# One feed-forward weight tile of each pair in three fp32r passes, with the memory of the split input reused

## The diff under test

The scope of x_split ends early in the list of allocations, and its 64 KB per partition are given to six more raw buffers (usable once the last key tile is used) and five pairs of high and low buffers; the split tiles take the home that is free first. From step 3 on the value tile of each up pair is split and multiplied in three fp32r passes of 130 columns; the gate tile stays whole. The up input is scaled by the norm once (h2n), is split once, and the convolution of these steps reads the sums in PSUM. Besides this, max(z, 0) of the first six stick-breaking heads moves to ScalarE, so that VectorE's running sum adds two operands; a piece of the key projection that was issued between two heads' products goes back to its place; and GpSimd fills the halo queries of a pair after splitting the next key tile.

```diff
@@ -40,13 +40,17 @@
 OWN0 = S - T
 PAIRS = H // 2
 W = 1024
-RAWS, LATE_RAWS, RING = 6, 2, 3
+RAWS, RING = 6, 3
 WARM = 20
 SB, FX = 0, 1
 UNITS = 2 * (H + 1)
 SB_HALO, FX_HALO = H, 2 * H + 1
 HALO_AT = 72
+RELU_HEADS = H - 2
 DOWN_LAG, TAIL_LEAD = 4, 8
+SPLIT_UP = 3
+X_RAWS = 6
+X_PAIRS = KT - X_RAWS // 2
 
 
 CG_MIX, CG_FFN, CB_GATE = 0, KT, 2 * KT
@@ -93,32 +97,35 @@
 ITEM_OF_X = {n: i for i, (kind, n) in enumerate(ITEMS) if kind == "x"}
 
 
+def split_up(c, f):
+
+    return c == 1 and f >= SPLIT_UP
+
+
 def whole(w):
 
-    return ORDER[w][0] in ("q", "gate", "branch", "out", "up")
-
-
-SPLIT = [w for w in range(NW) if not whole(w)]
-FIRST_DOWN = SPLIT.index(WIDX["down", 0])
-
-
-def slot_of(w):
-
-    if whole(w):
-        return None
-    n = SPLIT.index(w)
-    if n >= FIRST_DOWN:
-        late = (n - FIRST_DOWN) % (KT + RING)
-        return ("ring", (FIRST_DOWN + late - RING - 2) % RING) if late < RING else ("x", late - RING)
-    if RING <= n < RING + 2:
-        return ("keys", n - RING)
-    return ("ring", n if n < RING else (n - RING - 2) % RING)
-
-
-PREV = [max([u for u in range(w) if slot_of(u) and slot_of(u) == slot_of(w)], default=None) for w in range(NW)]
-
-
-LATE_ITEM = [ITEM_OF_W[WIDX["out", RAWS]], ITEM_OF_W[WIDX["up", 0, 0]] + RAWS + 1]
+    return ORDER[w][0] in ("q", "gate", "branch", "out") or ORDER[w][0] == "up" and not split_up(*ORDER[w][1:])
+
+
+
+
+HOME, HOME_FREE = {}, {}
+_free = [(None, ("ring", j)) for j in range(RING)] + [(None, ("keys", j)) for j in range(2)]
+for _w in (w for w in range(WIDX["branch", 0]) if not whole(w)):
+    HOME_FREE[_w], HOME[_w] = _free.pop(0)
+    if HOME[_w][0] == "ring":
+        _free.append((_w, HOME[_w]))
+_free += [(WIDX["k", 2 * PAIRS - 1], ("late", j)) for j in range(X_PAIRS)]
+for _w in (w for w in range(WIDX["branch", 0], NW) if not whole(w)):
+    _free.sort()
+    HOME_FREE[_w], HOME[_w] = _free.pop(0)
+    _free.append((_w, HOME[_w]))
+
+
+LATE_RAW = {}
+LATE_RAW.update({ITEM_OF_W[WIDX["gate", 11]] + j: (RAWS + j, WIDX["k", 2 * PAIRS - 1] + 1) for j in range(X_RAWS)})
+LATE_RAW[ITEM_OF_W[WIDX["up", 0, 0]]] = (RAWS + X_RAWS, WIDX["out", 0])
+LATE_RAW[ITEM_OF_W[WIDX["up", 0, 0]] + RAWS + X_RAWS + 1] = (RAWS + X_RAWS + 1, WIDX["up", 0, 0])
 LOAN_ITEM, LOAN_END = ITEM_OF_W[WIDX["v", FX, 0]], ITEM_OF_W[WIDX["gate", 14]]
 RAW, _free = [], list(range(RAWS))
 for _i in range(len(ITEMS)):
@@ -126,8 +133,8 @@
         LOAN = _free.pop(0)
     if _i == LOAN_END:
         _free.insert(0, LOAN)
-    if _i in LATE_ITEM:
-        _free.insert(0, RAWS + LATE_ITEM.index(_i))
+    if _i in LATE_RAW:
+        _free.insert(0, LATE_RAW[_i][0])
     RAW.append(_free.pop(0))
     _free.append(RAW[-1])
 RAW_PREV = [max([j for j in range(i) if RAW[j] == RAW[i]], default=None) for i in range(len(ITEMS))]
@@ -170,7 +177,6 @@
         ring_h = [sb(f"ring_h{j}", [P, W], F32R) for j in range(RING)]
         ring_l = [sb(f"ring_l{j}", [P, W], F32R) for j in range(RING)]
         x_scaled = sb("own_x_scaled", [P, KT, T])
-        xhl = sb("x_split", [P, KT, 2, S], F32R)
         v_t = sb("v_split", [P, TB * H * 2 * HD], F32R)
         v = v_t[:].rearrange("p (t h s d) -> p t h s d", t=TB, h=H, s=2)
         kk = sb("k_split", [P, 4, S], F32R)
@@ -219,11 +225,17 @@
         gates = [gates_by[m // 2][:, m % 2, :] for m in range(2 * KT)]
         mix = cum_t[:].rearrange("p (k t) -> p k t", k=KT)
         h2 = rms_t[:].rearrange("p (k t) -> p k t", k=KT)
+        h2n = x_scaled[:]
+        h2hl = q_t[:].rearrange("p (s k t) -> p s k t", s=2, k=KT)
         sq2 = [norm[:, T * j:T * j + T] for j in range(1, 4)]
         cum_halo = stage_t[0:2 * H, 0:S]
         act_t = v_t[:, 0:FT * 2 * P].rearrange("p (f s t) -> p f s t", f=FT, s=2)
         cum_buf = [raw[LOAN], cum]
-        raw += [o_t[:, 0:W], cum_t[:, 0:W]]
+        with nc.sbuf_tensor("x_split", [P, KT, 2, S], F32R) as xhl:
+            pass
+        raw += [sb(f"raw_x{j}", [P, W])[:] for j in range(X_RAWS)] + [o_t[:, 0:W], cum_t[:, 0:W]]
+        late_h = [sb(f"late_h{j}", [P, W], F32R) for j in range(X_PAIRS)]
+        late_l = [sb(f"late_l{j}", [P, W], F32R) for j in range(X_PAIRS)]
         x_own = prob_t[:, 0:KT * T].rearrange("p (k t) -> p k t", k=KT)
         x2 = prob_t[:, KT * T:2 * KT * T].rearrange("p (k t) -> p k t", k=KT)
         y_tmp = [stage_t[:, 2 * T * j:2 * T * (j + 1)].rearrange("p (b t) -> p b t", b=2) for j in range(4)]
@@ -246,7 +258,7 @@
         trio = [t[:].rearrange("p (b n) -> p b n", b=2) for t in (pj, sc[0], sc[1])]
         out_bank = [trio[j][:, b, :] for j in (2, 0, 1) for b in range(2)]
 
-        raw_in = [sem(f"raw_in{j}") for j in range(RAWS + LATE_RAWS)]
+        raw_in = [sem(f"raw_in{j}") for j in range(RAWS + X_RAWS + 2)]
         w_high, low_v, low_g, w_used = sem("w_high"), sem("low_v"), sem("low_g"), sem("w_used")
         cols_sem, mats_sem, masks_sem, pad_sem = sem("cols_in"), sem("mats_in"), sem("masks_in"), sem("pad_in")
         ones_set, eps_set, gq_set = sem("ones_set"), sem("eps_set"), sem("gq_set")
@@ -263,7 +275,8 @@
         k_half, k_staged, k_sq, k_norm, k_ln, k_inv, k_normed, k_high, k_low = (sem(n) for n in (
             "k_half", "k_staged", "k_sq", "k_norm", "k_ln", "k_inv", "k_normed", "k_high", "k_low"))
         scored, halo_scored, score_free = sem("scored"), sem("halo_scored"), sem("score_free")
-        absd, expd, lned, summed, scanned, sb_w = (sem(n) for n in ("absd", "expd", "lned", "summed", "scanned", "sb_w"))
+        absd, expd, lned, relued, summed, scanned, sb_w = (sem(n) for n in (
+            "absd", "expd", "lned", "relued", "summed", "scanned", "sb_w"))
         fx_exp, inv_den, fx_w = sem("fx_exp"), sem("inv_den"), sem("fx_w")
         turned, pt_high, pt_low, pv_used = sem("turned"), sem("pt_high"), sem("pt_low"), sem("pv_used")
         half_out, o_sum, o_done = sem("half_out"), sem("o_sum"), sem("o_done")
@@ -275,18 +288,19 @@
         x_own_in, x2_done, x2_sq, ss_added, ss2, r2_ln, r2_done = (sem(n) for n in (
             "x_own_in", "x2_done", "x2_sq", "ss_added", "ss2", "r2_ln", "r2_done"))
         h2_done, u_normed = sem("h2_done"), sem("u_normed")
+        h2n_done, h2n_high, h2n_low = sem("h2n_done"), sem("h2n_high"), sem("h2n_low")
         u_tap2, u_tap1, u_conv, u_silu, a_full, a_high, a_low = (sem(n) for n in (
             "u_tap2", "u_tap1", "u_conv", "u_silu", "a_full", "a_high", "a_low"))
         half_done, out_copied, stored = sem("half_done"), [sem("out_copied0"), sem("out_copied1")], [sem("stored0"), sem("stored1")]
 
         def parts(w):
 
-            kind, j = slot_of(w)
+            kind, j = HOME[w]
             if kind == "ring":
                 return ring_h[j][:], ring_l[j][:]
             if kind == "keys":
                 return kk[:, 2 * j, :], kk[:, 2 * j + 1, :]
-            return xhl[:, j, 0, :], xhl[:, j, 1, :]
+            return late_h[j][:], late_l[j][:]
 
         def low_done(i):
 
@@ -315,6 +329,10 @@
         def scores_of(a):
 
             return halo_z[(SB_HALO, FX_HALO).index(a)] if a in (SB_HALO, FX_HALO) else sc[a % 2][:]
+
+        def u_of(f):
+
+            return u_full[f % 2] if f < SPLIT_UP else trio[f % 3]
 
         def halo_picked():
 
@@ -352,9 +370,9 @@
                         sp.wait_ge(w_used, ITEMS[j][1] + 1)
                     if ITEMS[j][0] == "x":
                         sp.wait_ge(squared, ITEMS[j][1] + 1)
-                elif i >= RAWS:
-
-                    sp.wait_ge(w_used, WIDX["out", 0] if RAW[i] == RAWS else WIDX["up", 0, 0])
+                elif i in LATE_RAW:
+
+                    sp.wait_ge(w_used, LATE_RAW[i][1])
                 if i == LOAN_END:
 
                     sp.wait_ge(score_free, SB_HALO + H)
@@ -404,10 +422,8 @@
                     hi, lo = parts(w)
                     pool.wait_ge(w_high, HIGH_COUNT[i])
                     pool.tensor_tensor(lo, raw[RAW[i]], hi.bitcast(F32), ALU.subtract).then_inc(low_g, 1)
-                    if ORDER[w][0] == "k" and ORDER[w][1] < PAIRS:
+                    if ORDER[w][0] == "k":
                         halo_queries(ORDER[w][1] - 1)
-                    if ORDER[w] == ("k", PAIRS - 1):
-                        halo_queries(PAIRS - 1)
             for p in range(PAIRS, 2 * PAIRS):
                 halo_queries(p)
 
@@ -661,12 +677,9 @@
 
                 if p == 0:
                     pe.wait_ge(v_low, TB)
-                if p < 2:
-                    if p:
-                        pe.wait_ge(q_scaled, Q_AT[FX, 0] + 1)
-                    keys(p, 0, range(KT))
-                else:
-                    keys(p, 0, range(1, KT))
+                else:
+                    pe.wait_ge(q_scaled, Q_AT[FX, p - 1] + 1)
+                keys(p, 0, range(KT))
                 if p == 0:
                     pe.wait_ge(f_summed, 2)
 
@@ -690,14 +703,13 @@
                     score(u)
                     if p and not n:
                         score_halo(p - 1)
```

(68 more changed lines are left out.)

## The computation

```python
h = rms_norm(x, g_mix); proj = h @ w_in            # q, k, v of two attentions, gates
y_sb = stick_breaking_attention(q_sb, k_sb, v_sb) @ w_o_sb
y_fx = forgetting_attention(rms_norm(q_fx), rms_norm(k_fx), v_fx, log_f) @ w_o_fox
x = x + (gates[0] * y_sb + gates[1] * y_fx) @ w_out
h = rms_norm(x, g_ffn)
u = causal_depthwise_conv(h @ w_up, conv_w, conv_b)  # width 3, D_FF = 2816, gate half and value half
x = x + (silu(u_gate) * u_val) @ w_down
```

## Baseline

| | |
|---|---|
| time, median of 3 runs | 471.19 us (469.43 to 471.46) |
| the profiled execution: time, span of its slowest core | 471.07 us, 469.3 us |
| busy over the span: TensorE, its weight loads | 97%, 86% |
| busy over the span: VectorE, ScalarE, GpSimd | 60%, 51%, 6% |
| DMA share and rate in 280-300, 300-330, 330-370 us | 0.36, 0.54, 0.97; 121, 182, 315 GB/s |
| TensorE busy of 40 us in 80-120 and in 120-160 us (stick-breaking heads) | 39.58, 36.82 us |
| VectorE scaling of one up pair, 128 x 260 | 0.42 us |

### Its profile

How to read it: one execution, slowest core, us unless ns; L and a number is a source line. 1 busy time by engine, 2 the same in 40 slices (tenths; PEclk the granted TensorE clock), 3 DMA queues, 4 the chain that set the end, 5 groups by cost and what they waited for, 6 DMA issues and landing times.

```text
span 469.3 us, 7664 instructions; the slowest of 8 cores (463.8 to 469.3 us)
## 1 busy us (share of the span) xinstructions
PE 455.5 (97%) x2998; PEld 402.8 (86%) x2998; DVE 282.0 (60%) x503; ACT 240.6 (51%) x410; POOL 26.7 (6%) x31
## 2 busy tenths in 40 slices
PE   5999999999998999999999999999999999999996
PEld 5788769887886888899988888898999999999994
DVE  1691415798988694834257584772422667666675
ACT  2890435579687586623163644556034445445453
POOL 0100000220201053000000000000000000000000
PEclk9799999999999899999999999999999999999999
DMA  7883002061101122113005162465899999999991
GB/s 228 253 245 119 2 0 91 0 228 45 60 31 46 45 90 80 57 46 135 1 36 186 48 178 91 148 219 172 272 304 327 307 315 323 305 328 328 306 306 46
DMA packets 21763, 74.45 MB, mean 159 GB/s; under 512 B 2352, under 2 KB 3776, under 8 KB 21728
## 3 DMA queue, kind: packets, MB, share of 16 engines
q1 hardware_dynamic: 19360, 68.91, 45.5%
q10 hardware_dynamic: 2368, 5.06, 3.2%
HBM read 73.40 MB, written 0.56 MB: 158 GB/s over the span
## 4 chain that ended last, share of the span: by engine, by line
PE 81%; DVE 7%; ACT 4%; DMA 3%; POOL 2%; issue 1%; SPq 0%; DVEq 0%; ACTq 0%; POOLq 0%
PE project L424 15%; PE scores L424 15%; PE turn_and_values L848 5%; PE project L461 4%; PE project L463 4%; PE project L462 4%; PE project L429 3%; PE project L430 3%; PE project L431 3%; PE turn_and_values L549 3%; PE scores L429 2%; PE scores L431 2%; PE scores L430 2%; PE scores L535 2%; DVE prob L1348 2%; DMA raw<-in_wall 2%
## 5 line engine op out<-in xcount | busy, mean ns | idle before, releaser
L461 PE MATMUL project<-x_split,ring_h 128*128 128x512 f32 x112 | 45.9, 410 | 2.9 <-POOL ring_l L406 2.9
L463 PE MATMUL project<-x_split,ring_l 128*128 128x512 f32 x112 | 44.0, 393 | 0.0
L462 PE MATMUL project<-x_split,ring_h 128*128 128x512 f32 x112 | 43.9, 392 | 0.0
L424 PEld LDWEIGHTS project<-own_x_scaled,raw 128*128 128x128 f32 x336 | 39.4, 190 | 2.9 <-DVE prob L1439 1.7
L424 PE MATMUL project<-own_x_scaled,raw 128*128 128x130 f32 x336 | 40.9, 276 | 0.0
L424 PEld LDWEIGHTS scores<-token_scale,raw 128*128 128x128 f32 x336 | 39.2, 190 | 0.7
L424 PE MATMUL scores<-token_scale,raw 128*128 128x130 f32 x336 | 39.7, 274 | 0.0
L1235 ACT ACTIVATE prob<-stage,cols 128x128 f32<-128x128 f32 x44 | 19.3, 486 | 29.3 <-DVE stage L1641 29.3
L429 PE MATMUL project<-ring_h,x_split 128*128 128x256 f32 (+1 forms) x112 | 33.3, 297 | 0.2 <-POOL ring_l L406 0.2
L431 PE MATMUL project<-ring_h,x_split 128*128 128x256 f32 (+1 forms) x112 | 32.9, 294 | 0.0
L430 PE MATMUL project<-ring_l,x_split 128*128 128x256 f32 (+1 forms) x112 | 32.9, 294 | 0.0
(11 more groups left out here) (253 smaller groups left out, 1034.4 us busy)
## 6 DMA issues: line engine op xcount, KB each, us to landing
raw<-in_wall SPq DMA_DIRECT2D x105, 512.0 KB, 6.2
attn_out<-in_wall SPq DMA_DIRECT2D x9, 512.0 KB, 6.3
raw<-in_xt SPq DMA_DIRECT2D x8, 512.0 KB, 5.0
cum<-in_wall SPq DMA_DIRECT2D x8, 512.0 KB, 6.1
raw<-neg_cum_forget ACTq DMA_DIRECT2D x4, 512.0 KB, 4.9
cum<-neg_cum_forget ACTq DMA_DIRECT2D x4, 512.0 KB, 5.4
prob<-in_xt ACTq DMA_DIRECT2D x1, 520.0 KB, 4.5
out<-attn_out ACTq DMA_DIRECT2D x1, 256.0 KB, 2.4
```

What stands on the lines that cost most here:

```text
L424: mm = pe.matmul(o[:, 0:T], raw[RAW[i]][:, kt * P:(kt + 1) * P], moving[:, kt, :], start=kt == first, stop=kt == last)
L461: pe.matmul(pjb[c], hi[:, kt, :], xh, start=kt == 0, stop=False)
L462: pe.matmul(pjb[c], hi[:, kt, :], xl, start=False, stop=False)
L463: mm = pe.matmul(pjb[c], lo[:, kt, :], xh, start=False, stop=kt == KT - 1)
```

## A guess before measuring

The prediction took TensorE, never idle, to bound the feed-forward steps, with DMA busy too (share 0.99). From 471.2 us it took 6.5 for the value tile and 1 for the stick-breaking part: 464 us, range 457 to 473.

## Measured

New time over old: 1.0239, so slower.

The changed kernel takes 481.59 us (median of 4 runs, 480.76 to 481.94) against 470.31 us before: ratio 1.0239, 95% interval 1.0202 to 1.0276. It is 11.3 us slower.

A forecast was written before the change was run, and what follows sets the result against it.

The forecast's parts named there:

- the price of an fp32r matmul of 130 columns: Value tile of the feed-forward steps: next matmul 0.06 us later, tile 1.4 to 1.45 us instead of 1.75, saving 6 to 7 us.
- The rival that the prediction named: Value tile: weight loads pace the matmuls at 0.11 us, tile 2.6 us, 16 us lost, about 486 us; slower 0.18.
- TensorE bounds the steps: Feed-forward steps: TensorE never idles, 40.00 of 40 us, with DMA share 0.99; one step lasts 4.96 us.
- VectorE was put at 4.1 of some 4.6 us in a step: Feed-forward steps: VectorE gains a 1.23 us split, loses the 0.42 us scaling, from about 3.3 us; tight but under.
- that lead: Six new raw buffers let DMA run ahead by 3.1 MB, about 10 us, covering the 6 to 7 us saved.
- the stick-breaking part: New GpSimd and key projection order removes most of a 2.9 us wait; 1 us counted, the next wait may take the rest.

## Review

### Why the prediction was wrong

**The main cause.** Splitting the value tile replaced 16 float32 matmul records by 24 fp32r matmuls, each with a load of 128 weight columns of its own. With such a load the starts lie 0.11 us apart in both forms (1.75 us over 16, 2.72 over 24): a matmul of 130 columns is too short to hide its load, so the tile takes 2.72 us instead of 1.75. Over 19 steps that is 17 us or more. With the value tile alone put back to float32 and the rest of the change kept, the kernel took 464.77 us, 0.9908 (0.9872 to 0.9945) of the 469.31 us before. With the matmuls moving 64 columns instead of 130 the starts stayed 0.11 us apart (479.44 us); with 64 instead of 128 weight columns loaded they came 0.063 us apart (460.16 us).

**The step that failed** is the price of an fp32r matmul of 130 columns. The prediction took it as 0.06 us from one gap in the trace of before, that between the single 128-column matmul that ends each score and the matmul behind it, and had the tile at 1.4 to 1.45 us, a gain of 6 to 7 us over 19 steps; it measured 2.72 us, a loss of 17. One gap is not a rate. The kernel after has the same sequence, and its timeline shows what the gap hid, first the matmuls and then their weight loads:

```profile
294.97 0.40 PE L518 MATMUL scores<-k_split,q_split 128*128 128x512 f32 x1
295.20 0.22 PE L520 MATMUL scores<-maskr,identr 128*128 128x128 f32 x1
295.26 0.45 PE L517 MATMUL scores<-k_split,q_split 128*128 128x512 f32 x1
295.55 0.40 PE L518 MATMUL scores<-k_split,q_split 128*128 128x512 f32 x1
295.79 0.40 PE L517 MATMUL scores<-k_split,q_split 128*128 128x512 f32 x1
```

```profile
294.97 0.19 PEld L520 LDWEIGHTS scores<-maskr,identr 128*128 128x128 f32 x1
295.21 0.19 PEld L517 LDWEIGHTS scores<-k_split,q_split 128*128 128x128 f32 x1
295.32 0.19 PEld L518 LDWEIGHTS scores<-k_split,q_split 128*128 128x128 f32 x1
295.56 0.19 PEld L517 LDWEIGHTS scores<-k_split,q_split 128*128 128x128 f32 x1
```

The weights of the short matmul (L520) were loaded while the 512-column matmul ahead of it ran, for 0.23 us. The load for the next one (L517) could begin only at 295.21, when the short one started. That next matmul has a start 0.06 us later, but its record is 0.05 us longer than others of its kind (0.45 against 0.40) and its successor follows 0.29 us behind instead of 0.23. The load behind its own starts 0.11 us after it (295.32), while the others start 0.23 us apart. The missing 0.05 us were paid one instruction later.

**The same could be read from long streams.** Matmuls of 256 columns stood in the kernel already, and here is their timeline in the kernel after:

```profile
203.10 0.28 PE L446 MATMUL project<-ring_l,x_split 128*128 128x256 f32 x1
203.21 0.28 PE L447 MATMUL project<-ring_h,x_split 128*128 128x256 f32 x1
203.33 0.28 PE L445 MATMUL project<-ring_h,x_split 128*128 128x256 f32 x1
203.45 0.28 PE L446 MATMUL project<-ring_l,x_split 128*128 128x256 f32 x1
```

They start 0.12 us apart (203.10 to 203.45 over 3), the 130-column ones 0.11, the 64-column ones 0.11: below some 256 columns a matmul with 128 weight columns gets no cheaper. The trace of before had these 256-column matmuls too, and one kind of stream as short as the new one, eight float32 transposes of 128 columns with 128 weight columns:

```profile
147.22 1.04 PE L535 MATMUL scores<-mats,prob 128*128 128x128 f32 x8
```

A record takes 0.27 us, so the eight start (1.04 - 0.27) / 7 = 0.11 us apart, not 0.06. They are transposes and not fp32r, so they do not settle the price, but nothing in a stream spoke for 0.06; the chance of 0.18 for a slower kernel was too small.

**The rival that the prediction named was the right one.** It said that the stream could be paced by its loads at 0.11 us, with 2.6 us for the tile and 16 us lost; measured were 2.72 us and 17.3. Its total of 486 us came out 4 us too high, mostly because the rest of the change gained 4.5 us where 1 was counted.

The Trainium skill's page "TensorE: Matmul & The Clock Gate" gives a weight load, in its section "LDWEIGHTS (loading the stationary operand)", as the number of weight columns divided by 1.2, in ns; the estimate by it is 107 ns for 128 columns and 53 for 64. The measured paces of 0.11 and 0.063 us agree with it, the second with a little more on top. The same page's section "Back-to-back issue gap" says about 81 ns from one matmul to the next at 128 columns in a stream with loads; here it was 0.11 us with fp32r at 130 columns, and the measurement decides.

**What was right.** TensorE bounds the steps: after the change it waited for nothing in them, and before only 1.0 us, for VectorE's activations, in the last down tiles. VectorE was put at 4.1 of some 4.6 us in a step, and it measured 4.1 us without delaying TensorE. The new buffers let DMA run ahead: its share from 300 to 330 us rose from 0.54 to 0.96. What that lead is worth was not run alone. With the value tile whole again and the new buffers kept, the step is 4.97 us, about what DMA needs for three tiles (1.57 MB at 319 GB/s, 4.9 us), and the steps as a whole fell by 1.2 us (110.8 to 109.6), of which 1.0 us is that wait for the activations. With 64 weight columns loaded the step fell to 4.74 us, and TensorE still waited for nothing in the steps; how much of that the lead did, no run shows.

**What was too small.** For the stick-breaking part 1 us was counted, since another wait might follow the 2.9 us one on GpSimd. None followed. In the kernel before GpSimd filled the halo queries of the last pair at 150.35 us, after waiting for TensorE, and only then split the next key tile, until 152.97; TensorE waited for 2.9 us. In the kernel after it split that tile at 138.91 us, ahead of the queries. The wait also had a second price, which the forecast left out. About 1 us after TensorE had begun to work again, its granted clock fell to 0.50 (1.2 GHz) until shortly before 158 us; in the kernel after it stays at 1.00 there, and the other seven cores of before show such a fall too. Here are lines of the kernel before, with the scores 0.42 us apart instead of 0.23, and one us of that stretch (busy us of TensorE, its loads, VectorE, ScalarE, GpSimd; then granted clock, DMA share, GB/s):

```profile
153.11 0.47 PE L461 MATMUL project<-x_split,ring_h 128*128 128x512 f32 x1 [2.89 <-POOL ring_l L406]
...
155.29 0.63 PE L501 MATMUL scores<-k_split,q_split 128*128 128x512 f32 x1
155.71 0.63 PE L502 MATMUL scores<-k_split,q_split 128*128 128x512 f32 x1
```

```profile
155.00:156.00 1.00, 1.00 (x5) 0.90 (x4) 1.00 (x1) 0.38 (x1) 0.00 (x0) 0.50 0.56 221
```

From the last score of its first head to that of its second, this pair of heads took 7.97 us (149.02 to 156.99) and the pair before it 3.82 (129.36 to 133.18), so the low clock cost about 1.2 us besides the 2.9. With them 0.9 us of shorter waits for key splits are gone. Up to the last score of the stick-breaking heads, 4.8 us were gained. The second attention behind them became 1.2 us longer, so 3.7 us remain. It shows no new waits, but matmuls that read x_split start further apart there, 0.233 us instead of 0.229 at 512 columns (39 from 150.69 to 159.79 us after, 37 from 158.57 to 167.04 before). Why they do is open.

What removed the wait is not separated. GpSimd's new order did make the tile ready earlier, but the piece of the key projection that needed it was also moved back, by 3.0 us of other matmuls (147.47 to 150.45 us in the kernel after), which alone would have about covered the wait. Neither was run alone, nor was the move of max(z, 0) to ScalarE.

### What to carry to other kernels

Cost a split matmul by its weight loads as well as by its columns: three fp32r passes load a tile's weights 24 times where float32 left 16 records, so they can replace it with profit only if the rows moved are long enough to hide a load of 0.11 us for every 128 x 128 weights. Here 130 columns were not; at 512 columns the starts lie 0.23 us apart, well over the 0.11 of a load, but no run shows what the split would gain there. Read a rate from a long stream of equal instructions; a single short gap between two long neighbours says nothing, because the neighbour pays for it. When a change has several parts, a run with one part put back tells the useful ones apart: here 17 us of loss hid 4.5 us of gain.

### What the runs showed of the hardware

An fp32r matmul with 128 x 128 weights started 0.11 us after the one before it whether it moved 64 or 130 columns, and 0.12 us at 256; with 64 weight columns and 130 columns moved it was 0.063 us, all at a granted clock of 1.00 (2.4 GHz) in these stretches. Two passes in a row that use the same high part load it twice: each of the 24 matmuls of a tile has a load record of its own, and the starts within such a pair (431.49 to 431.60, in the run with 64 columns moved) are no closer than the others. The start in a matmul's record can lie ahead of the end of its weight load (start 295.26, load 295.21 to 295.40); the delay then showed in its duration (0.45 us instead of 0.40) and in the next start (0.29 us behind instead of 0.23). After a wait of 2.9 us (150.2 to 153.1 us in the kernel before) the granted clock fell to 0.50 (1.2 GHz) while TensorE was fully busy again, and its 512-column matmuls started 0.42 us apart instead of 0.23.
